# Attention scores issued head by head or two heads at a time, with the score and output banks rearranged

### What is the reference?

```python
def neighbourhood_attention(q, k, v, rpb):
    ...
    def row_block(r):
        rs = jnp.clip(r - kh // 2, 0, rows - kh)
        ...
        s = jnp.einsum('bchd,bicjhd->bhcij', q_row, k_win).astype(jnp.float32) * scale
        ...
        s = s + bias.astype(jnp.float32)[None]
        p = jax.nn.softmax(s.reshape(b, h, GRID_W, kh * WIN_W), axis=-1)
        ...
        return jnp.einsum('bhcij,bicjhd->bchd', p, v_win)
...
    o_a = neighbourhood_attention(q, k, v, rpb)
    o_f = fourier_mix(u, w_four, b_four)
    merged = jnp.concatenate([rmsnorm(o_a, g_attn_out), rmsnorm(o_f, g_four_out)], axis=-1)
```

### What was edited?

The scores go to four rotating banks (0, 1, 2 and 7) in place of three. The loop issues them in every other round, for heads m+2 and m+3 one right after the other, where it issued those of head m+2 in every round; the scores of head m now wait for the shift of head m-4 in place of m-3. Bank 7 being taken, the output of block q is transposed in the bank that held its products (5 or 6), and the sums of squares of the Fourier part go to bank 6. The first values of block q therefore wait until block q-2 has been placed, and those of block 1 until the sums have been moved.

```diff
--- before.py
+++ after.py
@@ -334,6 +334,9 @@
                 eng.wait_ge(evac_act, BY_ACT.index(g) + 1)
             else:
                 eng.wait_ge(evac_dve, BY_DVE.index(g) + 1)
+
+        S_BANKS = [bank[0], bank[1], bank[2], bank[7]]
+        O_BANKS = [bank[5], bank[6]]
 
         QT = [(a, b) for a in range(2) for b in range(4)]
         M = len(QT) * HEADS
@@ -657,7 +660,7 @@
                 a, b = QT[q]
                 act.wait_ge(o_tr, q + 1)
                 dst = oT[:].rearrange("p c (r w) -> p c r w", w=GRID_W)[:, :, QR * a:QR * a + QR, QC * b:QC * b + QC]
-                act.activation(dst, bank[7][:, :].rearrange("p (c r w) -> p c r w", c=NC, w=QC)[:, :, :, ::-1], ACT.Copy).then_inc(oT_set, 1)
+                act.activation(dst, O_BANKS[q % 2][:, :].rearrange("p (c r w) -> p c r w", c=NC, w=QC)[:, :, :, ::-1], ACT.Copy).then_inc(oT_set, 1)
 
             def split_wo_hi(i):
                 n, c = i // KD, i % KD
@@ -873,7 +876,7 @@
                 dve.wait_ge(bm_set, m + 1)
                 if m >= 2:
                     dve.wait_ge(p_set, m - 1)
-                dve.tensor_tensor_reduce(out=s_sb[:, m % 2, :], in0=bank[m % 3][:, 0:NK], in1=bm[:, m % 3, :], scale=1.0, scalar=3e38,
+                dve.tensor_tensor_reduce(out=s_sb[:, m % 2, :], in0=S_BANKS[m % 4][:, 0:NK], in1=bm[:, m % 3, :], scale=1.0, scalar=3e38,
                                          op0=ALU.add, op1=ALU.min, accum_out=s_min[:, m % 4:m % 4 + 1]).then_inc(s_shift, 1)
 
             def pT_copy(m):
@@ -906,7 +909,7 @@
                     sum_squares(NC - 1)
                 if m == 4:
                     dve.wait_ge(f_ssum, 1)
-                    dve.tensor_copy(ss_f[:], bank[7][:, 0:NT]).then_inc(f_moved, 1)
+                    dve.tensor_copy(ss_f[:], O_BANKS[1][:, 0:NT]).then_inc(f_moved, 1)
                 if m >= 8 and m % 8 == 2 and m // 8 - 1 < 7:
                     o_norm(m // 8 - 1)
                 if m >= 16 and m % 6 == 4 and (m - 16) // 6 < KD:
@@ -1350,10 +1353,10 @@
                 q, hd = m // HEADS, m % HEADS
                 a, b = QT[q]
                 rows = slice(DH * (hd % 2), DH * (hd % 2) + DH)
-                if m >= 3:
-                    pe.wait_ge(s_shift, m - 2)
+                if m >= 4:
+                    pe.wait_ge(s_shift, m - 3)
                 grid_k = kT[rows, hd // 2, :].rearrange("p (r w) -> p r w", w=GRID_W)
-                pe.matmul(bank[m % 3][:, 0:NK].rearrange("p (r w) -> p r w", w=KC), qT[rows, hd // 2, q * P:(q + 1) * P],
+                pe.matmul(S_BANKS[m % 4][:, 0:NK].rearrange("p (r w) -> p r w", w=KC), qT[rows, hd // 2, q * P:(q + 1) * P],
                           grid_k[:, 4 * a:4 * a + KR, COL_BASE[b]:COL_BASE[b] + KC], start=True, stop=True).then_inc(s_done, 1)
 
             def probs_T(m):
@@ -1369,8 +1372,10 @@
                 a, b = QT[q]
                 if m == 0:
                     pe.wait_ge(vk_in, 16 * 32)
+                if q == 1 and hd == 0:
+                    pe.wait_ge(f_moved, 1)
                 if q >= 2 and hd == 0:
-                    pe.wait_ge(o_normed, q - 1)
+                    pe.wait_ge(oT_set, q - 1)
                 wait_pT(pe, m)
 
 
@@ -1382,21 +1387,19 @@
 
             def o_T(q):
                 pe.wait_ge(o_scaled, q + 1)
-                if q:
-                    pe.wait_ge(oT_set, q)
                 for c in range(NC):
-                    last = pe.transpose(bank[7][:, c * P:(c + 1) * P], o_sb[:, q % 2, c * P:(c + 1) * P], ident)
+                    last = pe.transpose(O_BANKS[q % 2][:, c * P:(c + 1) * P], o_sb[:, q % 2, c * P:(c + 1) * P], ident)
                 last.then_inc(o_tr, 1)
 
             for m in range(-2, M + 1):
                 if m == -2:
                     pe.wait_ge(f2_tmp, NC - 1)
-                if m == -1:
                     pe.wait_ge(f2_dve, NC - 1)
                 if m == 0:
                     pe.wait_ge(f2_tmp, NC)
-                if m + 2 < M:
+                if m % 2 == 0 and m + 2 < M:
                     scores(m + 2)
+                    scores(m + 3)
                 if m == 0:
                     pe.wait_ge(f2_dve, NC)
                 if 0 <= m < M:
@@ -1407,7 +1410,7 @@
                     pe.wait_ge(y_summed, NC - 1)
                     pe.wait_ge(init_set, ONES)
                     for t in range(NT):
-                        last = pe.matmul(bank[7][:, t:t + 1], y_sq[:, 0, t * P:(t + 1) * P], ones_col[:], start=True, stop=True)
+                        last = pe.matmul(O_BANKS[1][:, t:t + 1], y_sq[:, 0, t * P:(t + 1) * P], ones_col[:], start=True, stop=True)
                     last.then_inc(f_ssum, 1)
                 if m >= 8 and m % 8 == 7 and m < M:
                     o_T(m // 8 - 1)
```

### Where does the old version spend its time?

How to read it: one execution, slowest core, us unless ns; L and a number is a source line. 1 busy time by engine, 2 the same in 40 slices (tenths; PEclk the granted TensorE clock), 3 DMA queues, 4 the chain that set the end, 5 groups by cost and what they waited for, 6 DMA issues and landing times.

```text
span 933.0 us, 11018 instructions
## 1 busy us (share of the span) xinstructions
PE 827.5 (89%) x3945; PEld 626.4 (67%) x3945; DVE 472.9 (51%) x653; ACT 343.9 (37%) x539; POOL 311.1 (33%) x297
## 2 busy tenths in 40 slices
PE   3999999999799999999999549999999999999700
PEld 3887888997476666678888436677677677677400
DVE  5652001211422444446444665777776776776367
ACT  5312122001323456563122225545545545545122
POOL 4511110000223456542100133444444444444136
PEclk8999999998755899999999659999999999999955
DMA  9311110119510000012551755999999989995185
GB/s 326 104 46 46 46 45 1 46 48 215 115 34 1 24 17 19 23 57 80 160 220 63 287 185 210 355 372 370 363 356 369 367 337 374 359 352 229 49 342 224
DMA packets 46250, 168.71 MB, mean 181 GB/s; under 512 B 11350, under 2 KB 21755, under 8 KB 37628
## 3 DMA queue, kind: packets, MB, share of 16 engines
q1 hardware_dynamic: 36988, 151.31, 44.8%
q0 software_dynamic: 9216, 16.80, 5.0%
HBM read 157.32 MB, written 27.54 MB: 198 GB/s over the span
## 4 chain that ended last, share of the span: by engine, by line
PE 83%; DMA 6%; DVE 5%; SPq 2%; issue 2%; ACT 1%; POOL 0%; POOLq 0%; ACTq 0%; DVEq 0%
PE bank L356 16%; PE bank L358 16%; PE bank L357 16%; PE bank L1521 12%; PE bank L1356 6%; PE bank L1379 5%; PE bank L1364 4%; PE bank L1483 3%; DMA mask<-c_mask 2%; SPq L452 2%; PE bank L1450 1%; DVE fin L1103 1%; DMA y_pair<-y_rows 1%; DMA x_in<-x 1%; PE bank L1442 1%
## 5 line engine op out<-in xcount | busy, mean ns | idle before, releaser
L1058 DVE TENSOR_TENSOR gu_lo<-gu_raw,gu_hi 128x2048 fp32r<-128x2048 f32 x64 | 146.2, 2287 | 53.3 <-ACT gu_hi L728 53.2
L728 ACT ACTIVATE gu_hi<-gu_raw 128x2048 fp32r<-128x2048 f32 x64 | 122.3, 1914 | 0.0
L356 PE MATMUL bank<-gu_hi,xgT_hi 128*128 128x512 f32 x256 | 116.1, 454 | 4.0 <-DVE xgT_lo L1064 4.0
L1521 PE MATMUL bank<-dn_raw,hidT 128*128 128x512 f32 x256 | 115.2, 593 | 1.3 <-DVE y_sb L1072 1.3
L1163 POOL TENSOR_TENSOR bm<-mask,bias_g 128x384 f32<-128x384 f32 x64 | 58.8, 932 | 168.6 <-DMA mask<-c_mask 117.8
L358 PE MATMUL bank<-gu_hi,xgT_lo 128*128 128x512 f32 x256 | 102.1, 399 | 0.0
L357 PE MATMUL bank<-gu_lo,xgT_hi 128*128 128x512 f32 x256 | 101.9, 398 | 0.0
L1211 POOL TENSOR_TENSOR idx_y<-slot_all,zero_i 128x1 uint32<-128x1 uint32 x32 | 59.2, 1849 | 83.6 <-DVE y_sb L1072 83.6
L1521 PEld LDWEIGHTS bank<-dn_raw,hidT 128*128 128x128 f32 x256 | 46.2, 190 | 47.5 <-issue 47.4
L876 DVE CUSTOM_DVE_ANT_0 s_sb<-bank,bm 128x384 f32<-128x384 f32 x64 | 35.7, 557 | 82.6 <-PE bank L1356 64.8
L356 PE MATMUL bank<-xT_hi,w_hi 128*128 128x512 f32 x192 | 75.3, 392 | 1.0 <-DVE w_lo L792 1.0
(11 more groups left out here) (203 smaller groups left out, 1534.5 us busy)
## 6 DMA issues: line engine op xcount, KB each, us to landing
gu_raw<-w_gu SPq DMA_DIRECT2D x32, 2048.0 KB, 14.1
dn_raw<-w_dn SPq DMA_DIRECT2D x32, 1024.0 KB, 8.5
w_raw<-w_in SPq DMA_DIRECT2D x8, 1024.0 KB, 5.2
y_pair<-y_rows SPq DMA_DIRECT2D x8, 1024.0 KB, 13.5
x_in<-x SPq DMA_DIRECT2D x8, 512.0 KB, 9.5
vk<-v_rows SPq DMA_DIRECT2D x32, 128.0 KB, 4.4
wo_raw<-w_out SPq DMA_DIRECT2D x16, 256.0 KB, 2.9
x_res<-x SPq DMA_DIRECT2D x16, 256.0 KB, 3.5
```

Source lines behind the costliest of these rows:

```text
L356: pe.matmul(dst, hi, rhi, start=first, stop=False)
L728: act.activation(gu_hi[h_at][:, 4 * j:4 * j + 4, :], gu_raw[r][:, 4 * j:4 * j + 4, :], ACT.Copy).then_inc(gu_hi_set, 1)
L1058: dve.tensor_tensor(gu_lo[r][:, 4 * j:4 * j + 4, :], gu_raw[r][:, 4 * j:4 * j + 4, :], gu_hi[h_at][:, 4 * j:4 * j + 4, :].bitcast(f32), AL ...
L1521: last = pe.matmul(bank[5 + half][:, :], hidT[:, c, :], dn_raw[rp][:, c, cols_], start=(c == 0), stop=(c == 1))
```

### What were the times without the change?

| | |
|---|---|
| time, three runs | 932.79, 937.45, 977.4 us; median 937.45 |
| profiled execution | 934.85 us, span 933.0 us |
| busy share of the span | PE 89%, DVE 51%, ACT 37%, POOL 33% |
| chain that ended last | PE 83%, DMA 6%, DVE 5% |
| of it the scores, L1356 | 6% |
| of it the values, L1379 | 5% |
| of it the transposed probabilities, L1364 | 4% |
| granted clock 240:244, 244:248, 248:252 us | 1.00, 0.82, 0.50 |
| granted clock 252:256 to 304:308, 308:312, 312:316 us | 0.50, 0.57, 1.00 |
| first product of attention's loop that waits for data, L1364 | starts at 250.83 us, after 6.14 us of idle PE |

### What was predicted before the run?

The PE was taken to bound attention (busy 19.56 of 20 us); 10 us for half-clock couples, 1.6 for scores moved to idle time and 17.5 for full-clock couples make 29, less 2 for stalls: 934.85 minus 27 is 908 us, range 888 to 923.

### Did it help?

Faster: a run takes 5.7% less time than it did.

The changed kernel takes 883.18 us (median of four runs, 881.42 to 885.15), the kernel before, on the same chip, 937.93. The ratio is 0.9434, with an interval of 0.9389 to 0.948: 5.7% faster. The runs of the kernel before scatter more than those of the changed one: one of its four here took 977.4 us, and the twenty that stood beside the experiments lie in three groups, 934 to 939, 947 to 953 and 963 to 966 us, with a mean clock over the span of about 0.91, 0.896 and 0.882, and ratios are taken against its fastest runs.

The account below looks back on a forecast made before the run.

Parts of the forecast that it names:

- neighbouring scores on different array rows run at the same time: In attention, scores on rows 0 to 63 and 64 to 127 overlap; the change makes 31 such couples in the loop.
- The size of the gain for a couple: In the attention loop, a couple's scores take 0.95 us instead of 1.68 at full clock, 1.75 instead of 3.16 at half.
- 2 for stalls: In attention, 2 us taken back from the gain, with GpSimd at about 80% of the stretch and ScalarE about 70%.
- half clock would hold for the same fifteen heads: In the attention loop, half clock lasts from before 250.8 to about 311 us, some 15 heads, as before.
- couples at half clock: Early in the attention loop, seven couples at half clock win 7 x 1.4 = 10 us.
- a score moved into idle time: One head's scores fall into the idle stretch ahead of the attention loop, winning 1.6 us.
- an earlier rise: In the attention loop, the clock may rise sooner than 311 us, giving up to 20 us more.
- The way to the other side: In attention, the new order fails to release the clock; 48 more heads cost about 3.0 us, about 970 us; slower 0.11.

### Why the gain was twice what was forecast

**The outcome and its cause.** Attention was bound by TensorE, and two things made it 53 us shorter there. The clock came to its upper level 5 us into the loop in place of 60 us into it, and at the full clock two heads take 2.99 us in place of 3.97. With neighbouring scores for the first ten heads alone the kernel took 906.8 us, beside 934 to 939 for the fastest runs of the one before; with all of them 883.2. Some 25 us of the gain are the clock's, by an estimate from rows, the rest is the shorter rounds. The stretch at half clock before was 310.88 - 250.83 = 60.1 us, with fifteen rounds, the sums of squares and two more sets of transposes in it; at the full clock that work is 15 x 1.99 + 1.77 + 0.95 = 32.6 us (the sums take 1.77 and the two sets 0.95), and about half of the changed kernel's own 4.7 us at half clock, 2.3 us, is still lost: 60.1 - 32.6 - 2.3 = 25. The kernel with neighbours for the first ten heads alone comes to the same: its attention is 161.4 - 132.5 = 28.9 us shorter than before, of which three couples in the loop are 3 x 0.98 and one head's scores moved ahead of the loop 0.84, which leaves 25.

**That neighbouring scores on different array rows run at the same time: right.** The forecast read it from the three heads that stood together ahead of the old loop. A couple takes 0.85 us on different rows and 1.49 with both heads on the same rows, the order kept. By the Trainium skill, "TensorE: Matmul & The Clock Gate", Part 3, The mechanism, products in different row groups overlap; the trace agrees, with a factor of 1.49 / 0.85 = 1.75 for two.

**The size of the gain for a couple: too small.** At the full clock the forecast was 0.95 us for a couple's scores in place of 1.68, so 0.73 won. The timeline shows 0.85, and another 0.14 us won on the products beside them, 0.98 in all. At half clock the estimate was 1.75 us for a couple, and it took 1.58. The term that was missing is the price of going from a 64-row to a 128-row product and back. With the scores over all 128 rows, the old order kept, one head's scores took 0.64 us in place of 0.84 and a head 1.64 in place of 1.99. Couples make that change half as often; on the same rows, with no overlap, they still won 3.97 - 3.63 = 0.34 us. The overlap adds 0.64. By the Trainium skill, "TensorEngine Tiling (Array Packing)", Key Properties, a change of the tiling mode drains the engine; the rows agree in that each change has a price, 0.35 us for going to 64 rows and back here. Behind the first output transposes the loop is 20.6 us shorter, where the forecast had 17.5 less 2 for stalls.

**That half clock would hold for the same fifteen heads: wrong, and this is the step that failed.** The forecast left the clock as it was, took 10 us for couples at half clock and 1.6 for a score moved into idle time, and named an earlier rise as a possibility of up to 20 us, outside its sum. The clock rose 5 us into the loop, and that was worth some 25 us. Up to the first output transposes the loop went from 59.1 to 26.7 us, 32.3 less, not 11.6.

**What kept the clock down.** By the profile the PE was busy without a gap for 60 us at the lower level, so waiting for data was not the reason. What held it was a single head's scores between products over all rows: they leave half the rows empty for 1.58 of 3.69 us of a round, and they change the row setting twice. Three changes show it. With the same work up to 253.7 us and one head's scores there in place of a couple, and so on in each round, the clock stayed down until 335 us and the kernel took 944.8. In the old order with the scores over all rows (each then adds those of two heads) it rose 3 us into the loop in both profiles, at 255 and 253 us, and five runs gave 892.7 to 895.8 us. With couples on the same rows it rose in between, at 272 us. That kernel changes the row setting as seldom as the changed one, and yet its first two couples did not bring the clock up, so the empty rows count. Whether the changes of setting count too is open: half the rows were empty there for 2.85 of 6.88 us, nearly the share of the single heads, and the clock still rose earlier than with them, in one profile. How the chip counts is not shown. By the Trainium skill, "TensorE: Matmul & The Clock Gate", What's actually happening, the lower level is the default and a busy engine releases it; by these rows an engine that the profile calls fully busy may still not do so.

**The way to the other side,** in the forecast, was that the new order might fail to release the clock at all. It released it behind the first couple of the loop in both profiles of kernels with overlapping couples, and the mean clock was 0.937 to 0.944 in all eight runs of the two. The old order was the risky one: its times lie in three groups from 934 to 966 us in the runs beside the experiments, those of the changed kernel within 4 us.

**What stays open.** With one head's scores in each round the clock rose at or right behind a set of output transposes in two profiles: in the kernel before behind its first set, which starts at 309.9 us, and with the clock held up ahead of the loop during its second set, at 336 us. But the first set of that kernel, at 305.8 us, had not raised it, nor had the first one, at 308.3, with the scores one by one in four banks, where it rose at 335 us, two us ahead of the second set. The groups lie about 15 us apart, near the 8 x 1.70 us that eight heads lose at half clock, which fits a release by one set of transposes or the next; that was only argued. Holding the clock up ahead of the old loop gave 910.9 us in the best run but lost it again in the profiled one, shortly behind sixteen one-column products; the changed kernel has the same products at full clock and kept it, so what dropped it is not known.

### What carries over to other kernels?

Put products that use different row groups of the array next to each other: the second was free here, and a longer run of the same row setting saves changes of setting (0.35 us for going to 64 rows and back). Read the granted clock of a stretch with the PE's busy share, as a fully busy PE can be at half clock for tens of microseconds when some of its products leave rows empty, and ask of every change to the PE's order what it does to the clock. Where the runs of a kernel scatter, as the old order did from 934 to 966 us, compare their mean clocks (0.91 down to 0.88 here): the scatter may be a stretch at half clock of varying length.

### What did the runs show of the hardware that was not expected?

- A lone float32 score product over 64 rows costs more in a stream of 128-row products than the same one over 128 rows: 0.84 against 0.64 us, start to start, at the same 384 columns. The products beside it cost less too, 0.15 us for a head.
- The clock stayed at 0.50 for 74 us and more with the PE busy all the time (44.00 of 44.00 and 30.00 of 30.00 us in two windows in a row).
- The clock also fell with no idle time before it, from 1.00 to 0.50 at 265 us, shortly behind 1.84 us of products with one moving column, which the changed kernel ran at 1.00 without losing it.
- With neighbours for the first ten heads alone it stayed up for single 64-row products too: 1.00 in each window through the 54 heads behind them. With the clock held up ahead of the old loop it did not.
